# One more expert chunk on chip before expert 0, in a different buffer, and the last modulation piece inside attention

## The chip, the cores and the metric

The kernel runs on one core of one Trainium2 chip, in float32. The metric is the device time of one launch in microseconds (us); lower is better.

## The reference, cut to what matters

One layer of a diffusion backbone for 128 context and 256 latent tokens of width 1024. Each half of the layer is scaled and shifted by a "modulation" of the condition vector, 6144 values wide, which the kernel computes in twelve pieces of 512.

```python
def trunk_layer(x, cond, p, layer_idx, ctx):
    mod = jax.nn.silu(cond) @ p['w_ada'] + p['b_ada']
    sh1, sc1, g1, sh2, sc2, g2 = [m[:, None, :] for m in jnp.split(mod, N_MOD, axis=-1)]
    h = rmsnorm(x, p['g_pre_mix']) * (1 + sc1) + sh1
    y, new_ctx = token_mixer(h, p, layer_idx, ctx)
    x = x + g1 * rmsnorm(y, p['g_post_mix'])
    h = rmsnorm(x, p['g_pre_ffn']) * (1 + sc2) + sh2
    y = expert_choice_ffn(h, p['w_router'], p['w_gate'], p['w_up'], p['w_down'])
    x = x + g2 * rmsnorm(y, p['g_post_ffn'])
    return x, new_ctx
...
    gates, idx = lax.top_k(aff.T, cap)
    xe = xf[idx]
    he = jax.nn.silu(jnp.einsum('ecd,edf->ecf', xe, w_gate)) * jnp.einsum('ecd,edf->ecf', xe, w_up)
    ye = jnp.einsum('ecf,efd->ecd', he, w_down) * gates[..., None].astype(xe.dtype)
```

`token_mixer` is an attention branch (8 heads) and a state-space branch, then an output projection. The expert part has 16 experts; each takes 16 context and 32 latent tokens and has gate, up and down matrices of 1024 x 2048, all of which must come from device memory once.

## The kernel before

**Weights.** All weights come in chunks of 1024 x 512 float32 (2048 KB), one DMA each, issued by SyncE (SP) in an order written out in the kernel. The mixer's chunks are the list `MIXER_CHUNKS`; an expert has twelve chunks, so the experts have 192, numbered n = 0 to 191. From n = 22 on they come in pairs (4096 KB), called units m = n // 2, from m = 11.

**Buffers.** `arena` is all of the on-chip memory. `slots` are six buffers of one chunk, at 0 to 96 KB of each partition. For experts 1 to 15 they are a ring of three pairs; a new unit is issued when TensorE (PE) has used up the unit that lay in the pair. In other places, which are dead by then, lie further chunks of expert 0: `early_6` (16 KB at 178), `early_7a`/`early_7b` and `early_8a`/`early_8b` (chunks 7 and 8, each in two parts). So nine chunks, 0 to 8, are on chip or on their way when expert 0 begins. SP then issues chunk 9 when PE has finished chunk 0, chunks 10 to 14 after chunks 1 to 5 (into slots 0 to 5), chunk 15 after chunk 6 (into `early_6`, a seventh buffer), chunks 16, 17, 18 after chunks 9, 10, 11, chunks 19 and 20 after unit 6 (n = 12 and 13, the first of expert 1), chunk 21 after unit 7, and unit 11 after unit 8.

**Order of the work.** After the state-space branch comes attention: 24 steps (8 heads x 3 token tiles, L695 and on), in each of which PE computes scores, transposes and values, and one `fill` of projection work (`middle`, L337 to 349). In steps 3, 6, 9, 12 and 15 a second fill, `ending`, computes one modulation piece: 16 small matmuls (`ada`, L485), followed one step later by four transposes (`ada_cm`, L495). Pieces 9 and 10 are the middle fills of steps 21 and 23. Then come the attention output projection (L755), the output projection `mixer_out` (L857), and between its parts the routing: VectorE (DVE) forms the new x, PE transposes it (L514) and computes router logits (L842), DVE takes the top tokens (`best`, L2173 to 2176), and PE gathers expert 0 to 3's tokens (`sample_part` L881, context tokens L921). The twelfth modulation piece is computed here: its weight chunk is issued after attention (L1232), its matmuls stand after `mixer_out(0, 1)`, its transposes after `router(0)`. Expert 0 (`first_expert`, matmuls L1027) is computed chunk by chunk; the other experts (L1056, L1076) follow.

Of the kernel before, what the change touches and what calls it, by code (L numbers as in the profile page):

```python
# [19 lines left out]
ALU = mybir.AluOpType  # L20
# [3 lines left out]
P = 128  # L24
# [32 lines left out]
def mixer_chunks():  # L57

    todo = [(("ada", n), "w_ada", ADA_ORDER[n] * CW, 0, slot) for n, slot in enumerate((0, 1, "a", "b"))]
    ring = [(("x", 4), "w_in", B0, 0), (("x", 5), "w_in", C0, 0)]  # L60
    for g in range(S_GROUPS):
        ring += [(("x", g), "w_in", X0 + g * CW, 0), (("z", g), "w_in", Z0 + g * CW, 0)]
    ring += [(("g", j), "w_in", GS0 + j * CW, 0) for j in range(2)]
    ring += [(("o_ssd", 2 * j + k), "w_o_ssd", j * CW, k) for j in range(2) for k in range(2)]
    todo += [(*c, n % 2) for n, c in enumerate(ring)]

    def w_in(kind, j, slot):
        return (kind, j), "w_in", {"q": Q0, "k": K0, "v": V0, "ga": GA0}[kind] + j * CW, 0, slot

    def ada(n, slot=3):  # L70
        return ("ada", n), "w_ada", ADA_ORDER[n] * CW, 0, slot

    todo += [w_in("v", 0, 2), w_in("v", 1, 3), w_in("q", 0, 0), w_in("k", 0, 1), w_in("ga", 0, 2), ada(4), ada(5)]
    todo += [w_in("q", 1, 0), ada(6), w_in("k", 1, 1), ada(7), w_in("ga", 1, 2), ada(8), ada(9)]
    todo += [(("o_attn", 0), "w_o_attn", 0, 0, 0), ada(10)]
    todo += [(("out", 0), "w_out", 0, 0, 2), (("o_attn", 1), "w_o_attn", CW, 0, 3), (("out", 1), "w_out", CW, 0, 1)]
    todo += [ada(11, "c")]
    return todo
# [102 lines left out]
def build(nc, t_in, t_out, consts, scratch):  # L181
    ctx = ExitStack()
    with ctx:
# [31 lines left out]
        def small(*shape):  # L215
# [79 lines left out]
        early_6, early_7a, early_7b = at(178, KT, CW), at(194, 6, CW), at(130, 2, CW)  # L295
        early_8a, early_8b = at(170, 4, CW), at(146, 4, CW)
# [3 lines left out]
        S0_s, S0_p = at(144, 2, GE * CAP_S), at(145, GE * CAP_P)  # L300
        idx0_s, idx0_p = at(145.25, GE * CAP_S), at(145.75, GE * CAP_P)
        idx_s, idx_p = at(154, NE * CAP_S), at(128, NE * CAP_P)
# [8 lines left out]
        late_row = at(160, CW)  # L311
# [6 lines left out]
        weight_slot = {0: slots[0], 1: slots[1], 2: slots[2], 3: slots[3], "a": slots[4], "b": at(134, KT, CW),  # L318
                       "c": early_6}
# [29 lines left out]
        middle[NA - 3], middle[NA - 2], middle[NA - 1] = ("ada", 9), ("ga", 7), ("ada", 10)  # L349
# [24 lines left out]
        def place(n):  # L374
            if n == 15:
                return "ff_early6", 2, early_6
            s_, count = ((n - 9) % FF_SLOTS, 2) if n < 15 else ((n - 16) % FF_SLOTS, 3)
            return f"ff_slot{s_}", count, slots[s_]
# [21 lines left out]
        def _(pe):  # L400
# [88 lines left out]
            def ada_cm(j):  # L489

                pe.wait_ge(sem(ada_at[j][0]), ada_at[j][1])
                b = x_bank()
                for ct in range(4):
                    row = late_row if j == 11 else mod_rows[:, j % 2]
                    mm = pe.transpose(b[:, ct * P:(ct + 1) * P], row[:, ct * P:(ct + 1) * P], ident)  # L495
                x_done(mm)
                AT["ada_x"].append(n_x[0])
# [389 lines left out]
            pe.wait_ge(sem("yg_ready"), 3)  # L887
            p_done(ada(11, p_bank()))
            chunk_used(("ada", 11))
            ada_at.append(("p_free", n_p[0]))  # L890
# [7 lines left out]
            ada_cm(11)  # L898
# [24 lines left out]

            pe.wait_ge(sem("p_free"), n_p[0] - 1)
            first_half_at = n_x[0]
            pe.wait_ge(sem("x_free"), first_half_at)
            pe.wait_ge(sem("pads_zero"), 3)

            def piece(kind, n):
# [13 lines left out]
                elif kind == "turn":  # L943
                    for j in range(NE // GE):
                        mm = pe.transpose(b[:, j * P:(j + 1) * P],
                                          SG_p[:, GE * j:GE * (j + 1), :].rearrange("p e c -> p (e c)"), ident)
# [35 lines left out]
            def first_expert():  # L982
# [11 lines left out]
                for c in range(EC):  # L994
# [3 lines left out]
                    if c in (6, 7, 8):  # L998
                        pe.wait_ge(sem(f"ff_early{c}"), 16 if c == 6 else 32)
                        w = early_6  # L1000
                    elif c < 6:
                        pe.wait_ge(sem(f"ff_slot{c}"), 16)
                        w = slots[c]
                    else:
                        name, count, w = place(c)
                        pe.wait_ge(sem(name), 16 * count)
                    if c < 8:
                        j, up = c // 2, c % 2
                        bank, src, k0 = 2 * up + j % 2, x_in, 0
# [6 lines left out]
                    for k in range(KT):  # L1016
                        w_k = w[:, k]
                        if c == 7:
                            w_k = early_7a[:, k] if k < 6 else early_7b[:, k - 6]
                        if c == 8:  # L1020
                            w_k = early_8a[:, k] if k < 4 else early_8b[:, k - 4]
# [154 lines left out]
        def _(sp):  # L1176
# [6 lines left out]
            for n in range(NM - 1):  # L1183
# [42 lines left out]
            load(0, 0)  # L1226
            sp.wait_ge(sem("x_ready"), AT["aT_last"])
            load(4, 4)
            used("o_attn", 1)
            load(3, 3)  # L1230
            sp.wait_ge(sem("attn_over"), 1)
            sp.dma_start(early_6.rearrange("p k n -> p (k n)"), mixer_w[NM - 1]).then_inc(sem("w_in_slotc"), 16)  # L1232
            load(5, 5)
            load_early(7, early_7a, 0)
            used("out", 0)
            load(2, 2)
            used("out", 1)
            load(1, 1)
            load_early(7, early_7b, 6)
            used("ada", 11)  # L1240
            load_early(6, early_6, 0)
            sp.wait_ge(sem("yg_ready"), 6)
            load_early(8, early_8a, 0)
            sp.wait_ge(sem("x_free"), AT["routed"])
            load_early(8, early_8b, 4)
            for n in range(9, 15):
                chunk_used_up(n - 9)
                load(n, n - 9)
            chunk_used_up(6)
            load_early(6, early_6, 0, 15)  # L1250
            for n in range(16, 22):
                if n < 19:
                    chunk_used_up(n - 7)
                else:
                    unit_used_up(6 if n < 21 else 7)
                load(n, n - 16)
# [28 lines left out]
        def _(pool):  # L1285
# [85 lines left out]
            pool.memset(xe0[:, :, :, CAP:HALF], 0.0).then_inc(sem("pads_zero"), 1)  # L1371
            pool.memset(xe[:, :, CAP:HALF], 0.0).then_inc(sem("pads_zero"), 1)
# [7 lines left out]
        def _(act):  # L1380
# [250 lines left out]
            b = p_take()  # L1631
            p_free(act.activation(late_row, b[:, :], ACT.Copy))
# [34 lines left out]
            for j in range(4):  # L1667
                act.wait_ge(sem("gu_ready"), j + 1)
                act.wait_ge(sem("h_done"), j + 1)
                act.activation(sg[:, j % 2, :], psum[:, j % 2, 0:2 * P], ACT.Silu).then_inc(sem("sg_ready"), 1)  # L1670
# [31 lines left out]
        def _(dve):  # L1702
# [520 lines left out]
            ada_cm(11)  # L2223
# [26 lines left out]
            dve.wait_ge(sem("pads_zero"), 3)  # L2250
# [57 lines left out]
            for j in range(4):  # L2308
                dve.wait_ge(sem("sg_ready"), j + 1)
                dve.tensor_tensor(h_sb[:, j % 2, :], sg[:, j % 2, :], psum[:, 2 + j % 2, 0:2 * P], ALU.mult)\  # L2310
# [22 lines left out]
            for e in range(1, NE):  # L2333
# [9 lines left out]
                if e == GE - 1:  # L2343
                    dve.wait_ge(sem("piece_free"), n_dispatch)
                if GE - 1 <= e < NE - 1:
# [72 lines left out]
```

## Time and profile before

| | us |
|---|---|
| median of three runs | 1704.53 (1703.97 to 1707.04) |
| profiled execution, its own time | 1707.67 |
| span of the profiled execution | 1705.8 |
| PE busy | 1528.0 (90%) |
| DVE, ACT, POOL busy | 474.0, 337.6, 90.1 |
| DMA | 512.42 MB, mean 300 GB/s |

The profile is of one execution. The span runs from the first to the last instruction; the device's own time for the same execution is 1.9 us longer. Engines: PE matmul, PEld its weight load, DVE, ACT, POOL (GpSimd), SP. A wait is put down to what ended it. "DMA share" of a stretch is the mean busy share of the 16 DMA engines.

### The profile page before, as it was taken

What the parts mean: (1) busy time and instruction counts of PE and PEld (TensorE: products, weight loads), DVE (VectorE), ACT (ScalarE), POOL (GpSimd) and SP (SyncE); (2) the same over time, 40 slices, a digit from 0 to 9 for tenths busy, and PEclk for the clock granted to TensorE, in tenths of its full rate; (3) what the DMA queues carried; (4) which work ended last, traced back from release to release, by engine and by line L of the source; (5) the groups of instructions that cost most, each with busy time, mean ns of one, the idle gap of its engine ahead of it and who ended that gap; (6) DMA issues with size and microseconds to landing.
All of it is one profiled execution on the core that took longest, in us unless ns stands there. A gap on an engine that the chain in (4) does not pass through costs nothing.

```text
span 1705.8 us, 15726 instructions
## 1 busy us (share of the span) xinstructions
PE 1528.0 (90%) x6362; PEld 708.8 (42%) x6362; DVE 474.0 (28%) x1112; ACT 337.6 (20%) x873; POOL 90.1 (5%) x121
## 2 busy tenths in 40 slices
PE   5999999999999999999998888878888788887887
PEld 2555555565545555557433232222222222322233
DVE  3347888640015555332111110000010000101002
ACT  2346565510024332012100000000000000010101
POOL 0003222200000002000000000000000000000000
PEclk9999999999999999999999999999999999999999
DMA  8235333314331526549999999999999999999995
GB/s 358 99 124 183 132 143 124 136 50 197 123 111 62 234 100 232 220 179 387 407 423 434 431 431 431 431 430 431 431 431 432 431 431 432 429 431 431 432 428 233
DMA packets 29607, 512.42 MB, mean 300 GB/s; under 512 B 3504, under 2 KB 3888, under 8 KB 9824
## 3 DMA queue, kind: packets, MB, share of 16 engines
q1 hardware_dynamic: 23472, 490.67, 68.8%
q0 software_dynamic: 5920, 20.61, 3.6%
q8 instruction: 51, 0.84, 0.2%
q14 instruction: 20, 0.16, 0.0%
q10 hardware_dynamic: 144, 0.13, 0.0%
HBM read 506.59 MB, written 4.82 MB: 300 GB/s over the span
## 4 chain that ended last, share of the span: by engine, by line
PE 52%; DMA 34%; DVE 9%; ACT 3%; issue 2%; DVEq 0%; SPq 0%; ACTq 0%
DMA arena<-in_expert_chunks 33%; PE psum L1056 14%; PE psum L708 7%; PE psum L462 6%; PE psum L680 5%; PE psum L473 3%; PE psum L1027 2%; PE psum L755 2%; PE psum L857 2%; ACT arena L1510 1%; DVE arena L1928 1%; PE psum L514 1%; PE psum L747 1%; PE psum L485 1%; PE psum L1085 1%
## 5 line engine op out<-in xcount | busy, mean ns | idle before, releaser
L1056 PE MATMUL psum<-arena 128*64 128x512 f32 x1856 | 433.0, 621 | 87.6 <-DMA arena<-in_expert_chunks 87.6
L1056 PEld LDWEIGHTS psum<-arena 128*64 128x64 f32 x1856 | 139.4, 142 | 367.2 <-issue 294.8
L1076 PE MATMUL psum<-arena 128*64 128x512 f32 x896 | 208.2, 619 | 45.3 <-DMA arena<-in_expert_chunks 45.3
L462 PE MATMUL psum<-arena 128*128 128x384 f32 x512 | 170.9, 491 | 1.6 <-DMA arena<-in_mixer_chunks 1.6
L1076 PEld LDWEIGHTS psum<-arena 128*64 128x64 f32 x896 | 66.2, 142 | 179.5 <-issue 118.5
L2323 DVE TENSOR_TENSOR arena<-arena,psum 128x512 f32<-128x512 f32 x30 | 20.6, 688 | 429.4 <-PE psum L1056 407.5
L708 PE MATMUL psum<-arena 128*128 128x384 f32 x384 | 127.9, 486 | 0.0
L473 PE MATMUL psum<-arena 128*128 128x512 f32 x288 | 125.9, 592 | 0.0
L462 PEld LDWEIGHTS psum<-arena 128*128 128x128 f32 x512 | 97.0, 192 | 68.7 <-issue 5.5
L1663 ACT ACTIVATE arena<-psum 32x512 f32<-32x512 f32 (+1 forms) x70 | 38.2, 546 | 426.6 <-PE psum L1076 394.9
L1683 ACT ACTIVATE arena<-psum 128x512 f32<-128x512 f32 x30 | 17.9, 597 | 393.5 <-PE psum L1056 368.0
L1292 POOL TENSOR_TENSOR arena<-arena 128x1 f32<-128x1 f32 x45 | 24.7, 548 | 1290.3 <-DVE arena L2376 923.9
L708 PEld LDWEIGHTS psum<-arena 128*128 128x128 f32 x384 | 71.7, 191 | 46.0 <-issue 1.5
L2329 DVE COPY arena<-psum 128x512 f32<-128x512 f32 x30 | 20.8, 692 | 248.1 <-PE psum L1066 248.1
L680 PE MATMUL psum<-arena 128*128 128x384 f32 x256 | 83.3, 487 | 1.8 <-DVE arena L1903 1.2
L473 PEld LDWEIGHTS psum<-arena 128*128 128x128 f32 x288 | 54.3, 190 | 65.8 <-issue 65.1
L680 PEld LDWEIGHTS psum<-arena 128*128 128x128 f32 x256 | 48.5, 190 | 36.3 <-DVE arena L1903 1.5
L1498 ACT ACTIVATE arena<-arena 128x128 f32<-128x128 f32 x192 | 57.3, 391 | 0.0
L1027 PE MATMUL psum<-arena 128*64 128x256 f32 x384 | 42.5, 380 | 0.9 <-DVE arena L2305 0.5
L857 PE MATMUL psum<-arena 128*128 128x512 f32 x96 | 42.5, 595 | 0.0
L755 PE MATMUL psum<-arena 128*128 128x384 f32 x128 | 42.0, 487 | 0.4 <-DVE arena L2067 0.4
L514 PE MATMUL psum<-arena 128*128 128x128 f32 (+1 forms) x218 | 38.5, 282 | 2.0 <-DVE arena L1983 1.2
(283 smaller groups left out, 1267.4 us busy)
## 6 DMA issues: line engine op xcount, KB each, us to landing
arena<-in_expert_chunks SPq DMA_DIRECT2D x82, 4096.0 KB, 22.0
arena<-in_mixer_chunks SPq DMA_DIRECT2D x40, 2048.0 KB, 8.1
arena<-in_expert_chunks SPq DMA_DIRECT2D x24, 2048.0 KB, 11.8
arena<-cs_rows POOLq DMA_DIRECT2D x24, 512.0 KB, 4.9
arena<-in_expert_chunks SPq DMA_DIRECT2D x6, 1024.0 KB, 17.1
arena<-in_h_cm POOLq DMA_DIRECT2D x8, 256.0 KB, 3.1
out_state<-arena POOLq DMA_DIRECT2D x8, 256.0 KB, 2.5
arena<-in_x_cm SPq DMA_DIRECT2D x1, 1536.0 KB, 6.8
```

The source lines that it names most:

```text
L462: mm = pe.matmul(b[:, 0:NTOK], w[:, k, ct * P:(ct + 1) * P], src[:, k, :], start=k == 0, stop=k == KT - 1)
L473: mm = pe.matmul(b[:, :], h1T[:, k, t * P:(t + 1) * P], w[:, k, :], start=k == 0, stop=k == KT - 1)
L514: mm = pe.transpose(b[0:width, at_:at_ + rows], src, ident[0:rows, 0:rows])
L680: mm = pe.matmul(psum[:, (n0 + ct) % 4, 0:NTOK], w[:, k, ct * P:(ct + 1) * P], oT[:, k2 * KT + k, :], start=k2 == 0 and k == 0, stop=k2 == ...
L708: mm = pe.matmul(b[:, 0:NTOK], w[:, k, n % 4 * P:(n % 4 + 1) * P], h1T[:, k, :], start=k == 0, stop=k == KT - 1)
L755: mm = pe.matmul(psum[:, o_bank[ct], 0:NTOK], w[:, k, ct % 4 * P:(ct % 4 + 1) * P], oTa[:, k, :], start=k == 0, stop=k == KT - 1)
L857: mm = pe.matmul(b[:, :], mergedT[:, k, t * P:(t + 1) * P], w_o[:, k, :], start=k == 0, stop=k == KT - 1)
L1027: mm = pe.matmul(psum[HALF * q:HALF * (q + 1), bank, 0:2 * P], src[:, k0 + k, :], w_k[:, 2 * P * q:2 * P * (q + 1)], start=bool(opens and ...
L1056: mm = pe.matmul(psum[HALF * q:HALF * (q + 1), hidden_banks(e, u)[up], :], x_in[:, k, :], w[q][:, k, :], start=k == 0, stop=k == KT - 1, t ...
L1076: mm = pe.matmul(psum[HALF * q:HALF * (q + 1), 5 + e % 2, :], hT[:, KT * u + k, :], w[q][:, k, :], start=bool(not u and k == 0), stop=bool ...
L1498: last = act.activation(e_, e_, ACT.Identity, scale=-1.0, bias=cs[:, t, 32 * d + 8 * g + h:32 * d + 8 * g + h + 1])
L1663: cp = act.activation(dst[CAP_S * i:CAP_S * (i + 1), c0 + q * width:c0 + (q + 1) * width], psum[HALF * q + lo:HALF * q + lo + CAP_S, bank, ...
```

## The change

1. The last modulation piece: piece 9 becomes the ending fill of step 18, piece 10 the middle fill of step 21, piece 11 that of step 23. Its chunk is loaded in the mixer's ring (slot 3) instead of `early_6`; its matmuls, copy (`late_row`) and transposes after `mixer_out` are gone.
2. Expert 0's chunks get other homes. Chunks 1 to 6 lie in slots 0 to 5, chunk 7 in the buffer at 178, chunks 8 and 9 in two parts each, and chunk 0 in two parts at 126 and 134 KB, where pads and routing masks lay. These masks move to 97 to 100 KB (rotary tables that are dead). Chunk 0's larger part is issued when the new x is written (`xnew_ready` 6), just ahead of expert 0.
3. In expert 0, ten chunks (0 to 9) are on chip or on their way. Chunk 10 is issued when chunk 1 is used up, chunks 11 to 15 after chunks 2 to 6, chunks 16 and 17 after chunks 10 and 11, chunks 18 and 19 after unit 6, chunks 20 and 21 after unit 7. There is no seventh buffer in this ring.
4. PE waits for one memset of pads instead of three before expert 0; GpSimd writes the other two after chunks 0 and 1 are used up; DVE's and PE's waits for them move later. Two result banks swap their order.

```diff
-    todo += [(("o_attn", 0), "w_o_attn", 0, 0, 0), ada(10)]
+    todo += [(("o_attn", 0), "w_o_attn", 0, 0, 0), ada(10), ada(11)]
...
-    todo += [ada(11, "c")]
...
-        early_6, early_7a, early_7b = at(178, KT, CW), at(194, 6, CW), at(130, 2, CW)
-        early_8a, early_8b = at(170, 4, CW), at(146, 4, CW)
+        early_7, early_8a, early_8b = at(178, KT, CW), at(194, 6, CW), at(130, 2, CW)
+        early_9a, early_9b = at(170, 4, CW), at(146, 4, CW)
+        early_0a, early_0b = at(134, 6, CW), at(126, 2, CW)
...
-        S0_s, S0_p = at(144, 2, GE * CAP_S), at(145, GE * CAP_P)
-        idx0_s, idx0_p = at(145.25, GE * CAP_S), at(145.75, GE * CAP_P)
-        idx_s, idx_p = at(154, NE * CAP_S), at(128, NE * CAP_P)
+        S0_s, S0_p = at(97, 2, GE * CAP_S), at(98, GE * CAP_P)
+        idx0_s, idx0_p = at(98.25, GE * CAP_S), at(98.75, GE * CAP_P)
+        idx_s, idx_p = at(154, NE * CAP_S), at(99, NE * CAP_P)
...
-        middle[NA - 3], middle[NA - 2], middle[NA - 1] = ("ada", 9), ("ga", 7), ("ada", 10)
+        ending[3 * 6] = ("ada", 9)
+        middle[NA - 3], middle[NA - 2], middle[NA - 1] = ("ada", 10), ("ga", 7), ("ada", 11)
...
         def place(n):
-            if n == 15:
-                return "ff_early6", 2, early_6
-            s_, count = ((n - 9) % FF_SLOTS, 2) if n < 15 else ((n - 16) % FF_SLOTS, 3)
-            return f"ff_slot{s_}", count, slots[s_]
+            s_ = (n - 10) % FF_SLOTS
+            return f"ff_slot{s_}", 2 if n < 16 else 3, slots[s_]
...
             mixer_out(0, 1, {2: sample_affinity})
-            pe.wait_ge(sem("yg_ready"), 3)
-            p_done(ada(11, p_bank()))
-            chunk_used(("ada", 11))
-            ada_at.append(("p_free", n_p[0]))
...
             AT["routed"] = n_x[0]
-            ada_cm(11)
...
-            pe.wait_ge(sem("pads_zero"), 3)
+            pe.wait_ge(sem("pads_zero"), 1)
...
-                        bank, src, k0 = 2 * up + j % 2, x_in, 0
+                        bank, src, k0 = 2 * up + 1 - j % 2, x_in, 0
...
-            load(0, 0)
+            load(1, 0)
             sp.wait_ge(sem("x_ready"), AT["aT_last"])
-            load(4, 4)
+            load(5, 4)
             used("o_attn", 1)
-            load(3, 3)
+            load(4, 3)
             sp.wait_ge(sem("attn_over"), 1)
-            sp.dma_start(early_6.rearrange("p k n -> p (k n)"), mixer_w[NM - 1]).then_inc(sem("w_in_slotc"), 16)
-            load(5, 5)
-            load_early(7, early_7a, 0)
+            load(6, 5)
+            load_early(7, early_7, 0)
+            load_early(8, early_8a, 0)
             used("out", 0)
-            load(2, 2)
+            load(3, 2)
             used("out", 1)
-            load(1, 1)
-            load_early(7, early_7b, 6)
-            used("ada", 11)
-            load_early(6, early_6, 0)
-            sp.wait_ge(sem("yg_ready"), 6)
-            load_early(8, early_8a, 0)
+            load(2, 1)
+            load_early(0, early_0b, 6)
+            sp.wait_ge(sem("xnew_ready"), 6)
+            load_early(0, early_0a, 0)
+            load_early(9, early_9a, 0)
+            load_early(8, early_8b, 6)
             sp.wait_ge(sem("x_free"), AT["routed"])
-            load_early(8, early_8b, 4)
-            for n in range(9, 15):
-                chunk_used_up(n - 9)
-                load(n, n - 9)
-            chunk_used_up(6)
-            load_early(6, early_6, 0, 15)
-            for n in range(16, 22):
-                if n < 19:
-                    chunk_used_up(n - 7)
+            load_early(9, early_9b, 4)
+            for n in range(10, 22):
+                if n < 18:
+                    chunk_used_up(n - 9 if n < 16 else n - 6)
                 else:
-                    unit_used_up(6 if n < 21 else 7)
-                load(n, n - 16)
+                    unit_used_up(6 if n < 20 else 7)
+                load(n, (n - 10) % FF_SLOTS)
...
             pool.memset(xe0[:, :, :, CAP:HALF], 0.0).then_inc(sem("pads_zero"), 1)
+            pool.wait_ge(sem("gu_ready"), 1)
             pool.memset(xe[:, :, CAP:HALF], 0.0).then_inc(sem("pads_zero"), 1)
...
-            b = p_take()
-            p_free(act.activation(late_row, b[:, :], ACT.Copy))
```

## Rows read from the trace of the kernel before

**Rows 1.** The page's part 2, the span in 40 slices.
```profile
PE   5999999999999999999998888878888788887887
GB/s 358 99 124 183 132 143 124 136 50 197 123 111 62 234 100 232 220 179 387 407 423 434 431 431 431 431 430 431 431 431 432 431 431 432 429 431 431 432 428 233
```
**Rows 2.** The page's parts 4 (first line) and 5 (busy, mean, idle before).
```profile
PE 52%; DMA 34%; DVE 9%; ACT 3%; issue 2%; DVEq 0%; SPq 0%; ACTq 0%
...
L1056 PE MATMUL psum<-arena 128*64 128x512 f32 x1856 | 433.0, 621 | 87.6 <-DMA arena<-in_expert_chunks 87.6
```
**Rows 3.** One stretch of experts by windows: engines' busy, PEclk, DMA share, GB/s.
```profile
1100.00:1200.00 100.00, 80.57 (x340) 27.48 (x342) 5.10 (x8) 7.09 (x12) 0.00 (x0) 0.93 1.00 431
```
**Rows 4.** Timeline of PE in attention, steps 15 and 16, then 18 and 19.
```profile
621.21 1.92 PE L485 MATMUL psum<-arena 128*32 128x512 f32 x16
...
629.57 0.60 PE L495 MATMUL psum<-arena 128*128 128x128 f32 x4
630.10 0.49 PE L747 MATMUL psum<-arena 64*128 64x128 f32 x4
...
644.20 0.92 PE L747 MATMUL psum<-arena 64*128 64x384 f32 x4
...
651.18 0.49 PE L747 MATMUL psum<-arena 64*128 64x128 f32 x4 [0.31 <-ACT arena L1550]
```
**Rows 5.** Timeline of all engines from the last output projection to expert 0.
```profile
766.65 1.92 PE L485 MATMUL psum<-arena 128*32 128x512 f32 x16
...
773.48 0.98 PE L495 MATMUL psum<-arena 128*128 128x128 f32 x4
...
774.25 1.92 PE L881 MATMUL psum<-arena 128*128 128x128 f32 x8
...
775.35 0.23 DVE L2167 TENSOR_SCALAR arena<-arena 128x16 f32<-128x16 f32 x1
...
775.96 0.42 PE L514 MATMUL psum<-arena 128*16 128x128 f32 x1
...
782.65 3.67 PE L1027 MATMUL psum<-arena 128*64 128x256 f32 x32 [0.41 <-DVE arena L2244]
```
**Rows 6.** Timeline of SP: start of single issues.
```profile
766.75 0.33 SPq L1197 DMA_DIRECT2D arena<-in_expert_chunks  x1
...
786.35 0.33 SPq L1197 DMA_DIRECT2D arena<-in_expert_chunks  x1
...
789.81 0.33 SPq L1197 DMA_DIRECT2D arena<-in_expert_chunks  x1
...
821.00 0.33 SPq L1197 DMA_DIRECT2D arena<-in_expert_chunks  x1
...
825.65 0.33 SPq L1197 DMA_DIRECT2D arena<-in_expert_chunks  x1
...
829.10 0.33 SPq L1197 DMA_DIRECT2D arena<-in_expert_chunks  x1
...
836.75 0.33 SPq L1197 DMA_DIRECT2D arena<-in_expert_chunks  x1
...
844.35 0.33 SPq L1197 DMA_DIRECT2D arena<-in_expert_chunks  x1
...
851.95 0.33 SPq L1261 DMA_DIRECT2D arena<-in_expert_chunks  x1
```
**Rows 7.** Lines by source: landing of the issues at 786.35, 789.81, 836.75, 851.95.
```profile
DMA to landing us min/median/max: 7.2/7.2/7.2
...
DMA to landing us min/median/max: 10.3/10.3/10.3
...
DMA to landing us min/median/max: 9.6/9.6/9.6
...
DMA to landing us min/median/max: 14.4/14.4/14.4
```

More of the change, by code:

```diff
@@ L310, in build @@
         h_wide, sg_wide = at(156, CW), at(158, CW)
-        late_row = at(160, CW)
         Gb = at(170, 2, D)
@@ L317, in build @@
         mod_rows = at(89.25, 2, CW)
-        weight_slot = {0: slots[0], 1: slots[1], 2: slots[2], 3: slots[3], "a": slots[4], "b": at(134, KT, CW),
-                       "c": early_6}
+        weight_slot = {0: slots[0], 1: slots[1], 2: slots[2], 3: slots[3], "a": slots[4], "b": at(134, KT, CW)}
         last_sq = at(32, 2, NT, CW)
@@ L493, in ada_cm @@
                 for ct in range(4):
-                    row = late_row if j == 11 else mod_rows[:, j % 2]
-                    mm = pe.transpose(b[:, ct * P:(ct + 1) * P], row[:, ct * P:(ct + 1) * P], ident)
+                    mm = pe.transpose(b[:, ct * P:(ct + 1) * P], mod_rows[:, j % 2, ct * P:(ct + 1) * P], ident)
                 x_done(mm)
@@ L922, in _ @@
                 (p_done if half else x_done)(mm)
+            assert (n_p[0] - 1) % 4 == 0
             pe.wait_ge(sem("p_free"), n_p[0] - 1)
@@ L943, in piece @@
                 elif kind == "turn":
+                    pe.wait_ge(sem("pads_zero"), 3)
                     for j in range(NE // GE):
@@ L997, in first_expert @@
                         pe.wait_ge(sem("hT_done"), 5)
[L998 to L1003, printed above, removed]
+                    if c == 0:
+                        pe.wait_ge(sem("ff_early0"), 32)
+                    elif c < 7:
+                        pe.wait_ge(sem(f"ff_slot{c - 1}"), 16)
+                        w = slots[c - 1]
+                    elif c == 7:
+                        pe.wait_ge(sem("ff_early7"), 16)
+                        w = early_7
+                    elif c < 10:
+                        pe.wait_ge(sem(f"ff_early{c}"), 32)
                     else:
@@ L1016, in first_expert @@
                     for k in range(KT):
[L1017 to L1021, printed above, removed]
+                        if c == 0:
+                            w_k = early_0a[:, k] if k < 6 else early_0b[:, k - 6]
+                        elif c == 8:
+                            w_k = early_8a[:, k] if k < 6 else early_8b[:, k - 6]
+                        elif c == 9:
+                            w_k = early_9a[:, k] if k < 4 else early_9b[:, k - 4]
+                        else:
+                            w_k = w[:, k]
                         if c == 0 and k == 4:
@@ L1181, in used @@
                 sp.wait_ge(sem(name), value)
-            for n in range(NM - 1):
+            for n in range(NM):
                 slot, m = chunk_slot[n], last_in_slot[n]
@@ L1669, in _ @@
                 act.wait_ge(sem("h_done"), j + 1)
-                act.activation(sg[:, j % 2, :], psum[:, j % 2, 0:2 * P], ACT.Silu).then_inc(sem("sg_ready"), 1)
+                act.activation(sg[:, j % 2, :], psum[:, 1 - j % 2, 0:2 * P], ACT.Silu).then_inc(sem("sg_ready"), 1)
             for j in range(2):
@@ L2222, in _ @@
             logits(0)
-            ada_cm(11)
             affinity(0)
@@ L2249, in _ @@
             link(dve.tensor_tensor(gpost[:, KT:2 * KT, :], mod[:, 40:48, :], wide(vec_a[:, 72:80], 2), ALU.mult))
-            dve.wait_ge(sem("pads_zero"), 3)
             def piece(kind, n):
@@ L2309, in _ @@
                 dve.wait_ge(sem("sg_ready"), j + 1)
-                dve.tensor_tensor(h_sb[:, j % 2, :], sg[:, j % 2, :], psum[:, 2 + j % 2, 0:2 * P], ALU.mult)\
+                dve.tensor_tensor(h_sb[:, j % 2, :], sg[:, j % 2, :], psum[:, 3 - j % 2, 0:2 * P], ALU.mult)\
                    .then_inc(sem("h_done"), 1)
@@ L2344, in _ @@
                     dve.wait_ge(sem("piece_free"), n_dispatch)
+                    dve.wait_ge(sem("pads_zero"), 3)
                 if GE - 1 <= e < NE - 1:
```

## The prediction, made before the changed kernel was run

> **What bounds the kernel now.** I read the page's slices first. In [rows 1] the reader sees two halves: up to about slice 18 PE is busy nine tenths or more and DMA moves far less than it can, and from there to the end the transfer rate stands at 430 or so while PE falls to seven or eight tenths. The groups say why: the expert matmuls' idle time is all ended by a landing of expert chunks, 87.6 us of it on one line, and DMA has a third of the chain [rows 2]. A stretch of experts by windows has a DMA share of 1.00 at 431 GB/s [rows 3]. A chunk of 2048 KB (2.097 MB) at that rate takes 4.87 us, and this is the currency of the case: once the transfers run without a break, the end of the kernel is the time at which the break-free stream begins, plus 4.87 us for each chunk still to come, plus an unchanged tail. PE's own speed matters only where it decides when a buffer comes free. So I ask: when, before and after, does the last hole in the stream close?
>
> I therefore read SP's issues one by one, because the start of an issue is the moment at which PE released the buffer, and their time to landing [rows 6, 7]. Expert 0 starts at 782.65 [rows 5]; chunk 0 is used up and chunk 9 issued at 786.35, chunk 10 at 789.81 (chunk 1 used up), chunk 16 at 821.00, chunk 17 at 825.65 (chunk 10 used up), chunk 18 at 829.10 (chunk 11 used up), chunk 19 at 836.75 (unit 6 used up), chunk 21 at 844.35 (unit 7) and unit 11, which is chunks 22 and 23, at 851.95 (unit 8). Unit 11 lands 14.4 us later, at 866.35. Behind it the queue holds at least one further unit: I take 866.35 as the point of comparison, since 168 chunks and the tail follow it in both kernels.
>
> **The change, part by part.**
>
> *The modulation piece in attention.* Attention is PE's: it has one short wait there in these rows. Step 15 has a modulation fill and step 18 has none, all else alike. From the fill's start (621.21) to step 16's scores at 630.10 are 8.89 us; from the same place in step 18 (644.20) to step 19's scores at 651.18 are 6.98 us [rows 4]. The difference, 1.91 us, is 16 matmuls and four transposes (0.60), less the 0.31 us that PE waited for ACT there. Pieces 10 and 11 only take the places of 9 and 10. The added chunk's DMA lies in SP's queue between two others with the gaps of before; DMA is far from full there [rows 1]. So all that follows attention is later by 1.91 us.
>
> *The piece gone from the routing.* Its 16 matmuls at 766.65 ran while PE would have waited for DVE's top-token search anyway, so they give nothing back. Its four transposes at 773.48 (0.77 us to the next start) stood between the router and the gather, which PE does without a break. Without them the first eight gather matmuls (774.25) would end 0.77 us earlier, but the transposition at 775.96 needs DVE's affinities, written at 775.35 + 0.23 = 775.58 [rows 5]. So the gain is 0.38 at that place, at least 0 and at most 0.77 (if DVE, rid of its share of the piece, is earlier as well). I take 0.4. ACT's copy (`late_row`) stood beside a wait of ACT: nothing. Expert 0 starts at 782.65 + 1.91 - 0.4 = 784.15, 1.5 us later.
>
> *Chunk 0, loaded late.* SP issues chunk 2 when `mixer_out` ends, 766.75 + 1.9 = 768.65 [rows 6]. A lone chunk lands 7.2 us after its issue [rows 7], so 775.85; then a quarter chunk (1.2) and the three quarters of chunk 0 (3.65): 780.7. Expert 0 wants it at 784.15. It is covered by 3.4 us; behind that it would cost its lateness one to one. Chunks 9 and the rest of 8 follow in the same queue and are wanted 28 us after the start. Fewer pads to wait for, the masks' move, the swapped banks: not on the path, since the start was released by DVE's last step [rows 5] and not by GpSimd; nothing. If GpSimd's later pads were waited for, it would be in expert 1, more than 40 us on.
>
> *The release of the first chunk.* Chunk 10 is issued where chunk 10 was issued before, when chunk 1 ends: 789.81 + 1.5 = 791.3. The stream begins with it, where before it began with chunk 9 at 786.35: 4.95 us later, and one chunk (4.87 us) shorter. These two cancel. If this were all, nothing would change.
>
> *The ring of six.* Before, seven chunks (9 to 15) could be in flight before the next release; now six (10 to 15). Chunk 10 lands at 791.3 + 7.2 = 798.5. The second of such a stream took 10.3 us and landed 6.6 after the first (789.81 + 10.3 against 786.35 + 7.2); then four at 4.87: chunk 15 lands at 798.5 + 6.6 + 19.5 = 824.6. Chunk 16 waits until chunk 10 is used up, 825.65 + 1.5 = 827.15, as PE's pace in expert 0 isn't set by DMA. So the queue is empty for 2.5 us and more, where before chunk 16 was issued at 821.00 with chunk 15 still under way. Chunk 16 lands at 834.35. Chunk 17, issued at 829.10 + 1.5 = 830.6, is again second behind a lone one: 10.3 us, 840.9. Chunk 18 waits for unit 6, 836.75 + 1.5 = 838.25; the issue with that release took 9.6 us [rows 7], so 847.85. Chunk 19 goes with it; 20 and 21 are released at 845.85 and unit 11 at 853.45, each well before the queue is empty, so five chunks follow without a hole: 847.85 + 24.35 = 872.2. Against 866.35 that is **5.9 us later**.
>
> In terms: later release 4.95, a chunk fewer -4.87, more holes between the landings +5.8. The sum by the last binding release is the one I trust, since earlier errors don't reach it: only the start of expert 0 (+1.5, bounds 1.1 and 1.9) and the landing of chunk 18 do. For that the nearest rows give 9.6 us (a release with a chunk under way) and 7.2 (a lone one, the lower end): 2.4 us less, and the sum would be +3.5.
>
> The Trainium skill has a page on this, "DMA: Bandwidth & Descriptors", section "Anatomy of one DMA": a transfer costs a fixed 2.0 us or so plus its bytes at 436 GB/s, and the fixed part is mostly the receipt after the last byte, so a waiting queue should go straight on. By the page a chunk would land 6.8 us after its release if nothing but its own transfer stood ahead, and the sum would be about +3.1. The lone chunk's 7.2 is near the page, the 10.3 and 9.6 of chunks issued behind one under way are not.
>
> In all: 1704.53 + 5.9 = **1710.4 us**. The profiled execution of before was itself above the median; on its scale, span 1705.8 + 5.9 = 1711.7.
>
> **The rivals.**
>
> *The hole costs less (second).* Chunks issued behind one under way lose nothing: chunk 16 at 834.35, 17 at 839.2, 18 at 838.25 + 7.2 = 845.45, then 24.35: 869.8, +3.5 us, 1708.0. For it: the rate is 431 whenever the queue is full [rows 3]. Against: two rows with 9.6 and 10.3 [rows 7].
>
> *The ring keeps up (the other side).* Ten chunks on chip are one chunk of transfer fewer, and if the stream from chunk 10 never has a hole, unit 11 lands at 798.5 + 6.6 + 12 x 4.87 = 863.5: -2.8 us, 1701.7, faster. It decides if chunk 10 is used up before about 821, when chunk 15 still has some 3.5 us to go as at 821.00 in [rows 6]. For it, PE would have to be 6 us faster through the first eleven chunks; I see no wait for DMA there that could go.
>
> *Chunk 0 lands late.* If routing's smaller transfers, or the queue ahead of it, make chunk 0 land after 784.15, expert 0 and all later releases shift with it. At 3.4 us more than I reckon it begins to cost; 2 us beyond that give +7.9, 1712.4. A halved PE clock in the routing, which now has more idle time in it, would come out the same way: the four transposes took 0.98 us there and 0.60 in attention [rows 4, 5], so up to a microsecond or so.
>
> **How the numbers follow.** My forecast (+4.7 to +7) has 0.6, the cheaper hole (+2.5 to +4.7) 0.18, a late chunk 0 or slow start (above +7) 0.13, the ring that keeps up 0.09. About 0.2% (3.4 us) is what a measurement of this kernel can tell from no change. The range goes from 1706.0, which takes in the cheaper hole and its bound with some spread of the median (three runs span 3 us), to 1713.5. Slower by over 0.2% (above 1707.9): the forecast, the late start and half of the cheaper hole, less a little for spread, 0.76. Within 0.2%: 0.17. Faster: 0.07.
>
> **What would show it.** Right: piece 9's matmuls in step 18 and attention over 1.9 us later; expert 0's first matmul near 784; an issue of chunk 16 near 827 that lands 7 us later, and a stretch at about 825 to 828 with the DMA engines idle; unit 11 landing near 872; the rate flat at 431 after it. Wrong: chunk 16's issue ahead of chunk 15's landing, or a PE wait for chunk 0 at the start of expert 0, or a stream that catches up after 866, for which I see no spare rate.

## The result and the profile after

| | before | after |
|---|---|---|
| median of 8 runs each, us | 1704.89 | 1709.99 |
| lowest and highest | 1703.69, 1707.04 | 1709.86, 1712.51 |
| span of the profiled execution | 1705.8 | 1708.1 |

The ratio is 1.0032, 95% interval 1.0023 to 1.0041: slower by 5.1 us, where 5.9 us was forecast. In the page's slices of the kernel after, the two halves of [rows 1] are still there, and the rate behind them is the same:

```profile
PE   5999999999999999999998887878888778988797
GB/s 358 99 145 166 140 132 124 136 54 192 129 106 89 207 99 291 221 173 344 351 434 433 430 432 430 430 431 432 432 429 431 432 432 430 429 431 432 432 427 256
```

The change moved nothing in the steady half; what it did lies in slices 15 to 20. The timeline of PE in attention, steps 18 and 19, answers to [rows 4]:

```profile
642.20 1.92 PE L482 MATMUL psum<-arena 128*32 128x512 f32 x16
...
651.09 0.49 PE L743 MATMUL psum<-arena 64*128 64x128 f32 x4
```

From the fill to the next scores are 8.89 us, to the hundredth what step 15 took before, against 6.98 for step 18 before: 1.91 us more. The timeline of PE from the last output projection to expert 0 answers to [rows 5]:

```profile
761.32 5.32 PE L853 MATMUL psum<-arena 128*128 128x512 f32 x12
767.92 0.48 PE L885 MATMUL psum<-arena 16*128 16x128 f32 x2 [1.28 <-DVE arena L2175]
769.50 1.32 PE L510 MATMUL psum<-arena 128*128 128x128 f32 x8 [1.10 <-DVE arena L2135]
771.62 3.39 PE L838 MATMUL psum<-arena 128*128 128x16 f32 x16 [0.80 <-DVE arena L2146]
774.85 2.05 PE L877 MATMUL psum<-arena 128*128 128x128 f32 x8
...
776.92 3.67 PE L877 MATMUL psum<-arena 128*128 128x128 f32 x24
...
783.80 6.48 PE L1027 MATMUL psum<-arena 128*64 128x256 f32 x58 [0.41 <-DVE arena L2237]
```

The modulation's matmuls and transposes are gone, and yet expert 0 starts 17.13 us after the output projection's end (SP's issue behind it is at 766.67), where before it took 15.90 (766.75 to 782.65). The router's 16 matmuls (L838) take 3.39 us, where the kernel before took 1.93 and waited less ahead of them:

```profile
769.58 1.32 PE L514 MATMUL psum<-arena 128*128 128x128 f32 x8 [0.59 <-DVE arena L2141]
771.70 1.93 PE L842 MATMUL psum<-arena 128*128 128x16 f32 x16 [0.81 <-DVE arena L2152]
```

The windows of the kernel after say why; the third column from the end is the granted clock, as a share of 2.4 GHz:

```profile
770.00:771.00 1.00, 0.81 (x6) 0.42 (x4) 0.96 (x5) 0.86 (x1) 0.00 (x0) 1.00 0.96 410
771.00:772.00 1.00, 0.38 (x3) 0.41 (x3) 1.00 (x3) 0.29 (x2) 0.00 (x0) 0.91 0.92 393
772.00:774.00 2.00, 2.00 (x12) 2.00 (x11) 0.13 (x2) 0.00 (x0) 0.54 (x1) 0.50 0.94 393
774.00:776.00 2.00, 2.00 (x10) 2.00 (x11) 0.64 (x3) 0.08 (x1) 0.53 (x1) 0.50 1.08 455
776.00:778.00 2.00, 2.00 (x12) 1.86 (x11) 1.16 (x6) 0.22 (x2) 0.00 (x0) 0.50 1.03 442
778.00:779.00 1.00, 1.00 (x8) 1.00 (x8) 0.90 (x6) 0.16 (x1) 0.00 (x0) 0.68 0.88 369
```

PE was granted half its clock (1.2 instead of 2.4 GHz) for some 6.8 us, from about 771.8 to 778.6, behind three waits of 1.28, 1.10 and 0.80 us. In the kernel before the low stretch was about 3.4 us long (773.6 to 777.0) and began as the router's matmuls ended. Its windows:

```profile
772.00:774.00 2.00, 2.00 (x18) 2.00 (x18) 0.45 (x3) 0.00 (x0) 0.85 (x2) 0.91 0.94 397
774.00:776.00 2.00, 2.00 (x12) 1.92 (x11) 1.22 (x6) 0.31 (x2) 0.61 (x3) 0.50 1.17 496
776.00:778.00 2.00, 2.00 (x15) 2.00 (x14) 1.45 (x7) 0.31 (x1) 0.00 (x0) 0.74 0.95 410
```

Then the stream. SP's issues of chunks 10, 16, 17, 18, 20 and of unit 11 in the kernel after, which answer to [rows 6], and the times to landing of chunks 10, 16, 18, 20 and unit 11, to [rows 7]:

```profile
790.96 0.33 SPq L1197 DMA_DIRECT2D arena<-in_expert_chunks  x1
826.80 0.33 SPq L1197 DMA_DIRECT2D arena<-in_expert_chunks  x1
830.25 0.33 SPq L1197 DMA_DIRECT2D arena<-in_expert_chunks  x1
837.89 0.33 SPq L1197 DMA_DIRECT2D arena<-in_expert_chunks  x1
845.50 0.33 SPq L1197 DMA_DIRECT2D arena<-in_expert_chunks  x1
853.10 0.33 SPq L1256 DMA_DIRECT2D arena<-in_expert_chunks  x1
```
```profile
DMA to landing us min/median/max: 7.3/7.3/7.3
DMA to landing us min/median/max: 7.1/7.1/7.1
DMA to landing us min/median/max: 7.3/7.3/7.3
DMA to landing us min/median/max: 11.0/11.0/11.0
DMA to landing us min/median/max: 18.0/18.0/18.0
```

And the windows of the kernel after at the place where the queue was to run empty (the last two columns are DMA share and GB/s):

```profile
822.00:824.00 2.00, 2.00 (x13) 0.92 (x13) 0.81 (x2) 1.50 (x4) 0.00 (x0) 1.00 0.08 33
824.00:826.00 2.00, 2.00 (x22) 1.35 (x20) 1.77 (x3) 0.00 (x0) 0.00 (x0) 1.00 0.00 0
826.00:828.00 2.00, 2.00 (x22) 1.35 (x20) 0.00 (x0) 0.00 (x0) 0.00 (x0) 1.00 0.44 98
...
1100.00:1200.00 100.00, 78.61 (x341) 26.12 (x336) 4.41 (x7) 6.50 (x11) 0.00 (x0) 0.95 1.00 431
```

The DMA engines stand nearly idle from about 822; chunk 15 lands at 824.1, chunk 16 is issued 2.7 us later, at 826.80, and unit 11 lands at 853.10 + 18.0 = 871.1 (forecast 872.2), 87.3 us after expert 0's start. In the kernel before that was 83.7.

### The profile page after: what moved, and what is told of

Its sections match the earlier page's. It is cut to its first block, busy times and chain, and to the rows that moved or that the text cites. A ratio compares the mean times of both kernels' runs of the same rounds, so it can differ in the third digit from the quotient of the medians.

```text
span 1708.1 us, 15730 instructions
## 1 busy us (share of the span) xinstructions
PE 1530.3 (90%) x6362; PEld 711.0 (42%) x6362; DVE 473.6 (28%) x1112; ACT 337.4 (20%) x873; POOL 90.0 (5%) x121
## 4 chain that ended last, share of the span: by engine, by line
PE 52%; DMA 34%; DVE 9%; ACT 3%; issue 2%; DVEq 0%; SPq 0%; ACTq 0%
DMA arena<-in_expert_chunks 33%; PE psum L1056 14%; PE psum L704 7%; PE psum L459 6%; PE psum L676 5%; PE psum L470 3%; PE psum L1027 2%; PE psum L751 2%; PE psum L853 2%; ACT arena L1506 1%; PE psum L1076 1%; DVE arena L1922 1%; PE psum L482 1%; PE psum L510 1%; PE psum L743 1%
```

## The experiments

Two numbers of each trace tell the theories apart: *routing*, from SP's issue behind the last output projection to expert 0's first matmul, and *lead*, from there to the landing of unit 11 (the issue of unit 11 plus its time to landing). The ratio is to the kernel before, with its 95% interval.

| run | routing | low clock there | lead | median us | ratio |
|---|---|---|---|---|---|
| before | 15.90 | 3.4 | 83.7 | 1704.89 | 1 |
| after | 17.13 | 6.8 | 87.3 | 1709.99 | 1.0032 (1.0023 to 1.0041) |
| piece_only | 18.2 | 10.2 | 83.7 | 1709.39 | 1.0027 (1.0017 to 1.0036) |
| chunks_only | 15.9 | 3.4 | 87.0 | 1708.49 | 1.0016 (1.0007 to 1.0025) |
| extra16 | 17.7 | 10.2 | 87.2 | 1710.43 | 1.0030 (1.0019 to 1.0041) |
| ring7 | 16.95 | 6.8 | 82.3 | 1706.72 | 1.0008 (0.9999 to 1.0017) |
| slow17 | 17.0 | 6.8 | 91.9 | 1715.30 | 1.0059 (1.0046 to 1.0072) |
| filler | 15.8 | none | 89.0 | 1709.13 | 1.0025 (1.0016 to 1.0034) |
| ring8 | 17.4 | 10.2 | 79.5 | 1706.17 | 1.0005 (0.9996 to 1.0014) |
| ring8_filler | 15.8 | none | 79.7 | 1706.16 | 1.0004 (0.9995 to 1.0013) |
| ring8_fill_small | 16.4 | 3.4 | 79.8 | 1704.57 | 0.9995 (0.9986 to 1.0004) |
| piece_fill | 17.6 | 6.8 | 85.7 | 1708.58 | 1.0017 (1.0008 to 1.0025) |
| ring8_late | 14.9 | none | 81.3 | 1704.13 | 0.9991 (0.9982 to 1.0000) |
| ring8_late_fill | 15.9 | 3.4 | 79.5 | 1703.30 | 0.9987 (0.9979 to 0.9996) |

Routing, low clock and lead are those of one profiled execution each. The low clock moves between executions; medians are over 5 to 12. The row of the kernel before has the eight runs made beside the kernel after; those made beside the later runs (27 to 33 of them) have medians of 1705.15 to 1705.79, and each ratio is to the ones made beside it.

**The two halves of the change, each alone.** piece_only is the kernel before with the lines below. Besides, the piece's matmuls and transposes behind `mixer_out` are gone, and chunk 6 is loaded when piece 11's chunk was.

```diff
-    todo += [(("o_attn", 0), "w_o_attn", 0, 0, 0), ada(10)]
+    todo += [(("o_attn", 0), "w_o_attn", 0, 0, 0), ada(10), ada(11)]
...
-    todo += [ada(11, "c")]
...
-        middle[NA - 3], middle[NA - 2], middle[NA - 1] = ("ada", 9), ("ga", 7), ("ada", 10)
+        ending[3 * 6] = ("ada", 9)
+        middle[NA - 3], middle[NA - 2], middle[NA - 1] = ("ada", 10), ("ga", 7), ("ada", 11)
...
```

> The kernel before with the modulation piece alone moved into attention; nine chunks and seven buffers as before. Release theory (the end follows the start of expert 0 plus the number of chunks that must still land after unit 6 is used up): expert 0 starts 1.5 to 3 us later relative to attention's step 15, five chunks land after unit 6's release as before, so 1.5 to 3 us slower than before, 1706.4 to 1708. Rival, that the piece is the whole cost: 5 us slower, 1710. Rival, that it costs nothing: 1705.

chunks_only is the changed kernel with these lines undone (its last modulation chunk lies in `early_7` until it is used, and chunk 7 follows):

> The changed kernel with the modulation piece put back behind the output projection; ten chunks and six buffers as in the changed kernel. Release theory: expert 0 starts as before, but six chunks instead of five land after unit 6's release, less a smaller hole, so unit 11 lands 3.6 us later than before relative to expert 0's start: 1708.5. Rival, that the piece is the whole cost: 1705. Rival, that the ring is the whole cost and the piece free: 1710.

The lead went with the chunks and not with the piece: 83.7 with the piece alone, 87.0 with the chunks alone. chunks_only's median is what was expected, 2.7 us above the 1705.77 of the kernel before beside it. piece_only's, 1709.4, is 3.6 above that and above its 1706.4 to 1708: its routing took 18.2 us, at a low clock for 10.2 us of it. The windows of piece_only:

```profile
768.00:770.00 2.00, 0.48 (x2) 0.29 (x2) 1.83 (x6) 0.40 (x2) 0.55 (x1) 1.00 0.74 164
...
772.00:774.00 2.00, 1.60 (x8) 1.44 (x7) 1.10 (x3) 0.26 (x2) 0.54 (x1) 0.50 0.97 418
...
778.00:780.00 2.00, 1.96 (x11) 1.90 (x11) 1.39 (x8) 0.00 (x0) 0.00 (x0) 0.50 1.02 406
```

**The empty queue near 825.** extra16 gives chunk 16 a buffer of its own, so that its issue (now at 813.78) no longer waits for chunk 10; chunk 17 goes with chunk 10 instead, and 18 and 19 still wait for unit 6.

```diff
...
+                if n == 16:
+                    chunk_used_up(7)
+                    load_early(7, early_7, 0, 16)
+                    continue
                 if n < 18:
-                    chunk_used_up(n - 9 if n < 16 else n - 6)
+                    chunk_used_up(n - 9 if n < 16 else 10)
...
```

> The changed kernel with a seventh buffer for chunk 16 alone (issued when chunk 7 is used up, 14 us earlier); chunk 17 goes with chunk 10's release, chunks 18 and 19 still wait for unit 6. The empty stretch of the queue near 825 closes. Release theory: unit 11 lands when it did, relative to expert 0's start (87.3 us after it), and the time stays at 1710. Rival, that the empty stretch near 825 is the cost as such: 2.5 to 5 us faster than the changed kernel, 1705 to 1707.5.

The hole near 825 closed, and nothing came of it, because the idle time only moved: chunk 17 lands at 836.4, chunk 18 still waits for unit 6 (838.95), and the engines stand idle there instead. The windows of extra16, then unit 11's time to landing (issued at 854.16, so 872.1, against 871.1 after):

```profile
824.00:826.00 2.00, 2.00 (x19) 1.28 (x20) 1.75 (x3) 0.74 (x2) 0.00 (x0) 1.00 1.06 451
...
836.00:838.00 2.00, 2.00 (x12) 0.69 (x10) 0.00 (x0) 0.00 (x0) 0.00 (x0) 1.00 0.00 0
...
DMA to landing us min/median/max: 17.9/17.9/17.9
```

**The chunks behind unit 6's release.** ring7 uses the same buffer and also moves the ring up by one slot, so that chunk 18 goes with chunk 11 and only 19 waits for unit 6. slow17 goes the other way: chunk 17 waits for unit 6 too, seven chunks land after it.

```diff
 ring7
-                if n < 18:
-                    chunk_used_up(n - 9 if n < 16 else n - 6)
+                if n < 19:
+                    chunk_used_up(n - 9 if n < 16 else n - 7)
                 else:
-                    unit_used_up(6 if n < 20 else 7)
+                    unit_used_up(6 if n < 21 else 7)
...
 slow17
-                if n < 18:
+                if n < 17:
                     chunk_used_up(n - 9 if n < 16 else n - 6)
...
```

> The changed kernel with the seventh buffer and the whole ring moved up by one: chunk 18 is issued when chunk 11 is used up, only 19 waits for unit 6, so five chunks land after unit 6's release as in the kernel before. Release theory: unit 11 lands 83.7 us after expert 0's start instead of 87.3, 3.6 us faster than the changed kernel, 1706.4. Rival, that the cost lies elsewhere (late start alone, ten chunks in new places): 1710.

> The changed kernel with chunk 17 also held back until unit 6 is used up (in the changed kernel it goes with chunk 11), so that seven chunks instead of six land after that release. Release theory: one chunk more, 4.87 us, less the hole of 1.5 us that stood before chunk 20's landing in the changed kernel and closes: unit 11 lands 90.7 us after expert 0's start instead of 87.3, 3.4 us slower, 1713.4. Rival, that the number of chunks behind unit 6 doesn't matter as chunk 17 was early enough before: 1710.

Leads of 82.3, 87.3 and 91.9 with five, six and seven chunks behind that release: 5.0 and 4.6 us a chunk, and the medians follow: 1706.7, 1710.0, 1715.3. Unit 11 of ring7, issued at 853.05, then that of slow17, issued at 854.80:

```profile
DMA to landing us min/median/max: 13.0/13.0/13.0
```
```profile
DMA to landing us min/median/max: 22.6/22.6/22.6
```

One window of each kernel, from 816 to 846, shows the same as idle time: PE is busy almost throughout, and only the DMA share differs. In this order, the kernel after, extra16, ring7 and slow17:

```profile
816.00:846.00 30.00, 30.00 (x200) 14.14 (x196) 4.57 (x8) 3.60 (x9) 0.00 (x0) 1.00 0.79 319
816.00:846.00 30.00, 29.97 (x200) 14.44 (x200) 4.14 (x7) 3.61 (x9) 0.00 (x0) 1.00 0.79 318
816.00:846.00 30.00, 30.00 (x199) 14.17 (x196) 4.62 (x8) 3.60 (x9) 0.00 (x0) 1.00 0.95 388
816.00:846.00 30.00, 29.48 (x198) 14.29 (x198) 4.57 (x8) 3.60 (x9) 0.00 (x0) 1.00 0.63 247
```

That is 6.3, 6.3, 1.5 and 11.1 us without transfers: a chunk less in ring7, a chunk more in slow17, and the same in extra16 as in the kernel after. So extra16 does not show that idle time is free. It shows that an earlier issue removes none while a later release still holds as many chunks back; counting the chunks behind the last release and counting idle time give the same answer.

ring7's lead is 1.4 us less than expected: chunk 19 landed 7.1 us after its release, where the same chunk took 9.6 before. slow17's is 1.2 us more than expected, and its median 1.9. In its trace chunk 20 landed 6.1 us behind chunk 19, though it had been issued 15.7 us before its landing. I had taken such a gap for a hole that would close. It is none, for the DMA share from 856 to 863 is 1.02:

```profile
856.00:863.00 7.00, 6.07 (x29) 2.50 (x31) 0.68 (x2) 0.00 (x0) 0.00 (x0) 1.00 1.02 433
```

Why that landing comes late under full transfer stays open.

**Work in PE's waits.** The changed kernel with eleven extra matmuls between the output projection's end and the router (5, 4 and 2 in the three waits):

```diff
+            def keep_busy(n):
+                m = n_p[0]
+                pe.wait_ge(sem("p_free"), m - 3)
+                for _ in range(n):
+                    pe.matmul(psum[:, m % 4, 0:2 * P], ones, cst[:, 0:2 * P], start=True, stop=True)
...
```

> The changed kernel with eleven extra matmuls (ones by a constant block, 256 columns, results overwritten) in the places where PE waits between the end of the output projection and the router. They compute nothing that is used. Clock theory (the routing became slower because PE, rid of the modulation's 16 matmuls, idles there and is granted the lower clock for 6.8 us or longer instead of 3.4): the time from the last output projection to expert 0 goes from 17.1 us to 15.2 to 15.9 us, and the kernel is 1 to 2 us faster, 1708 to 1709. Rival, that the matmuls only delay what follows them, or that the slow routing has another cause: 17.1 us or more, 1710 or more.

In filler's routing (15.8 us) the clock stayed whole; the median, 1709.13, is just above the 1708 to 1709 expected. ring8_filler, one of the runs with eight buffers described below, has the same eleven matmuls; the timeline of its PE, then two of its windows:

```profile
766.80 2.32 PE L901 MATMUL psum<-arena 128*128 128x256 f32 x10
769.05 0.48 PE L907 MATMUL psum<-arena 16*128 16x128 f32 x2
...
771.30 1.04 PE L525 MATMUL psum<-arena 128*128 128x128 f32 x8
...
773.04 1.85 PE L853 MATMUL psum<-arena 128*128 128x16 f32 x16
```
```profile
772.00:774.00 2.00, 2.00 (x18) 1.90 (x15) 1.28 (x3) 0.00 (x0) 0.54 (x1) 1.00 0.85 356
774.00:776.00 2.00, 1.88 (x16) 1.69 (x16) 0.64 (x3) 0.20 (x2) 0.52 (x1) 1.00 1.11 467
```

The index product starts 2.1 us after SP's issue behind the output projection (766.99) where it was 1.25 in the kernel after, and the new x's transposes 4.3 instead of 2.8. In spite of this delay the router runs in 1.85 us instead of 3.39, and the routing as a whole is 1.3 us shorter. filler's median is 0.9 us below the changed kernel's, which is within the two intervals, and ring8_filler's is no better than that of ring8 without the matmuls. The effect in the trace is plain; that in the time is not shown by these runs.

**Eight buffers.** ring8 puts chunk 16 into chunk 7's buffer and chunk 17 into three dead places when chunk 9 is used up; 18 and 19 go with chunks 10 and 11, unit 11 with unit 7. ring8_filler adds the eleven matmuls, ring8_fill_small six (3, 2, 1), ring8_late puts the modulation piece back behind the output projection, and ring8_late_fill adds two matmuls to that (one before the transposes, one before the router). piece_fill is piece_only with the six.

```diff
...
+                elif n == 17:
+                    chunk_used_up(9)
+                    for part, k0 in late_parts:
...
-                unit_used_up(m - 3)
+                unit_used_up(7 if m == FIRST_PAIR else m - 3)
...
```

> The changed kernel with eight buffers ahead of expert 1: chunk 16 in the buffer of chunk 7, chunk 17 in three dead places when chunk 9 is used up, 18 and 19 with chunks 10 and 11, 20 and 21 with unit 6, unit 11 (22 and 23) with unit 7. Release theory: four chunks instead of six (two of them 22 and 23) land after unit 6's release, unit 11 lands about 79.5 us after expert 0's start; the queue is then short of releases at unit 12, which lands 90 to 91 us after it (97.0 in the changed kernel, 92.0 with seven buffers, 93.4 before). 1 to 2 us faster than with seven buffers: 1704.5 to 1706. Rival, that seven buffers already closed all that can be closed: 1706.7.

> Eight buffers, the piece inside attention, and the eleven extra matmuls. If both theories hold: 1 to 2 us faster than eight buffers alone, 1703 to 1704.5. Rival, that the extra matmuls don't help: as eight buffers alone.

> Eight buffers, the piece in attention, and six extra matmuls (3, 2 and 1 of 0.43 us each, sized to PE's waits) instead of eleven. Clock theory: the routing from the last output projection to expert 0 takes 15.0 us (17.4 without them, 15.8 with eleven, which delayed what follows by 1 us), so 1.5 us or so faster than eight buffers alone, 1704.7. Rival, that they don't help: 1706.2.

> The kernel before with the piece alone moved into attention (1709.4 without the extra matmuls), and the six extra matmuls in the routing. Clock theory: the routing takes 15.0 us instead of 18.2, so some 3 us faster, 1706.4, about 1 us slower than before. Rival, that the piece in attention is the cost: 1709.4.

> Eight buffers as in the run before, and the modulation piece put back behind the output projection. Release and clock theories together: the routing takes 15.9 us instead of 17.1 and attention 1.9 us less, expert 0 starts as in the kernel before, and unit 12 lands 90 to 91 us after it instead of 93.4: 2.5 to 3.5 us faster than before, 1701.5 to 1703. Rival, that the late piece costs as much as it gives: as eight buffers alone.

> Eight buffers with the piece behind the output projection, and two extra matmuls in PE's waits before the transposes and before the router. If the lower clock at the routing's end goes away, expert 0 starts up to 1 us earlier: 1703.2. If not: 1704.1.

Unit 11's lead shrank to 79.5 as reckoned, but unit 12 then waits for unit 9: it lands at 876.5, 92.0 us after expert 0's start, and with seven buffers it was 92.0 as well (875.8, from 783.75). So the eighth buffer gave nothing that the seventh had not; ring8's 1706.2 against ring7's 1706.7 says the same. The rival I had set against it holds, and ring8 missed its 1704.5 to 1706. Eleven extra matmuls gave nothing here (1706.16 where 1703 to 1704.5 was expected), six gave 1.6 us (1704.57, as expected, though the routing took 16.4 us and not 15.0), with intervals that still overlap. piece_fill missed its 1706.4: its profiled execution had 6.8 us of low clock in the routing all the same, from about 774.8 on. Filling PE's waits makes the low clock rarer or later; it doesn't rule it out. Nor is a later one free: in filler and ring8_late it fell in expert 0's first chunks instead, in piece_fill there as well, and their leads are 1.7 to 2.0 us longer than those of their like (89.0 against 87.3, 85.7 against 83.7, 81.3 against 79.5).

With the piece back in its old place and eight buffers the kernel is at 1704.13, and at **1703.30** with the two matmuls: 0.13% below the kernel before, its interval of 0.9979 to 0.9996 just clear of 1; ring8_late's ends at 1.0000. Of thirteen such intervals one may lie clear of 1 by chance, so this is a hint and not a proven gain. ring8_late missed its 1701.5 to 1703: unit 12 landed 94.1 us after expert 0's start and not 90 to 91, with the low clock in expert 0's first chunks. ring8_late_fill met its 1703.2, but not for the reason given: its trace still has 3.4 us of low clock in the routing, which took 15.9 us as before.

## Why the prediction was right

- *DMA bounds the end, and the rate is fixed.* Right: 431 GB/s after as before, and unit 11's lead orders the medians of the runs that differ in their buffers alone.
- *The piece adds 1.91 us to attention.* Right, 1.91. The three parts that I named do not give it, though: 1.92 + 0.60 - 0.31 is 2.21. They are busy times, and these overlap the next start; the difference of the starts is what counts.
- *Its going gives 0.4 us in the routing.* This term had the wrong sign. The routing took 1.23 us more, not 0.4 less, by a longer stretch at the low clock: of the profiled executions without extra matmuls, three with the piece in its old place have routings of 14.9 to 15.9, six without it 16.95 to 18.2 (the kernel after among them; ring8, extra16, piece_only, ring7 and slow17 are the others). The clock stood among my rivals as a way in which the start could come later, with a price of up to a microsecond, but not in the sum. That PE's extra idle time brings the low clock is borne out by filler and ring8_filler, in whose routings it is absent; piece_fill, with six matmuls in the same waits, has 6.8 us of it.
- *Chunk 0 is covered.* Right: it landed at 778.9 (forecast 780.7), and expert 0 was released by DVE, as before.
- *First release 4.95 us later, one chunk fewer.* The release was 4.61 us later (790.96 against 786.35), against a chunk's 4.87; the two nearly cancel, as forecast.
- *The ring of six costs 5.8 us of holes.* The place was right and the total near: from expert 0's start unit 11 lands 3.6 us later than before (forecast 872.2 - 784.15 = 88.05 against 83.7, so 4.35). The way there was not mine but that of the rival with the cheaper hole. Chunk 17 landed 8.6 us after its issue and not 10.3, chunk 18 7.3 us after its release and not 9.6; at 838.8 and 845.2 they were where that rival had them (839.2 and 845.45). From there neither was right: chunk 20 landed 6.4 us behind chunk 19 instead of 4.87, which brought back 1.5 us. That this came out near my number is luck. It was no hole in the transfers, for from 845 to 857 the DMA share of the kernel after is full:

```profile
845.00:857.00 12.00, 12.00 (x62) 4.54 (x60) 2.58 (x4) 0.60 (x1) 0.00 (x0) 1.00 1.02 434
```

- *What names the cost.* I wrote of the empty queue at 825. extra16 shows that it can't be mended there: the idle time moved to 834 to 840, and the lead and the time stayed where they were. What counts is the last release before the stream runs without a break, and how many chunks land behind it: six after, five in ring7, seven in slow17, 4.6 to 5 us for each. The kernel before had five as well, but its lead was 1.4 us longer than ring7's.
- *The sum.* Start of expert 0: 1.91 + 1.23 = 3.1 us later relative to attention, not 1.5. Lead: 3.6 us, not 4.35. Together 6.7 against 5.9 forecast, and 5.1 in the medians of eight runs each (4.2 to 4.8 if the later medians of the kernel before are taken). So the total was met more closely than its terms, in part because errors of both signs met in it.

The spans differ by 2.3 us only, and the trace shows where the rest is. The profiled execution of before had a low clock for 3.4 us in its first 45 us and that of after had none. The same window of before, then of after:

```profile
20.00:45.00 25.00, 20.75 (x100) 10.17 (x99) 10.85 (x32) 4.86 (x11) 0.00 (x0) 0.93 0.74 311
```
```profile
20.00:45.00 25.00, 21.49 (x107) 10.87 (x106) 11.51 (x34) 6.38 (x14) 0.00 (x0) 1.00 0.74 312
```

That execution was 1.9 to 2.0 us late from there to step 18 of attention (step 15's fill at 621.21 against 619.21), so that unit 11's landing moved by 4.8 us in the two traces and not 6.7. The other 2.5 us went in the steady half and the tail: the landings up to the last expert had 1.5 us more of irregular steps in the profile of before, and its end, which PE bounds, took 67.3 us from the last long wait for a unit instead of 66.3. These two are of one execution each and no experiment speaks to them, so why the medians lie at 5.1 and not 6.7 stays open.

## What to carry to other kernels

When a stream of weights bounds the second half of a kernel, count from the last release that it waits for: each chunk that must land behind it is a chunk's time at the end. Closing a hole ahead of that release alone is worth nothing, since the idle time comes back at the release. A chunk more on chip at the start is worth nothing if the ring behind it has a buffer fewer. And work taken off an engine that idles beside it anyway isn't free to take off: here 2.6 us of matmuls and transposes left the routing, and it became 1.2 us longer.

## What the runs showed of the hardware

- With the piece gone, PE's waits ahead of the router were 1.28, 1.10 and 0.80 us, where they had been none, 0.59 and 0.81, and the granted clock fell to 0.50 for 6.8 us (10.2 in three other runs), where it had been 3.4. The router's 16 matmuls took 3.39 us then and 1.93 before.
- The Trainium skill, "TensorE: Matmul & The Clock Gate", section "HAM oscillation — how this bites in real kernels", says that gaps between bursts of matmuls can drop the clock and slow the burst that follows. The trace agrees on the slower burst (3.39 us against 1.93). The page's case is one of longer waits for a DMA; here no single wait behind the output projection was longer than 1.28 us, and all were for VectorE.
- A lone chunk (2.097 MB) landed 7.1 to 7.4 us after its issue in ten of the traces. In the other four (filler, ring8_filler, ring8_fill_small, ring8_late_fill) the first chunk behind the routing took 8.6 to 8.8, and nothing here explains it. "DMA: Bandwidth & Descriptors", section "Anatomy of one DMA", of the Trainium skill gives a fixed 2.0 us plus the bytes at 436 GB/s, fitted to DMAs that GpSimd issues; an estimate from it for a chunk is 6.8 us. SyncE issues these, and the traces are 0.3 us and more above it.
- Behind a chunk still under way the issue's lead over the predecessor's landing does not set the landing. Issued 0.95 us ahead of it, a chunk landed 6.3 us behind its predecessor (chunk 18 after), 2.8 ahead 6.8 behind (chunk 19 before), 3.7 ahead 4.9 behind (chunk 17 after), 4.6 ahead 6.4 behind (chunk 20 after). A full queue lands a chunk every 4.87 us.
- A late landing is not idle time. From chunk 18's landing to chunk 20's in the kernel after are 11.3 us at 434 GB/s, an estimate of 2.3 chunks moved while two landed, so part of chunk 21 must have moved before chunk 20 had landed.
